# Twenty-eight resident expert blocks as three products of rounded parts and rests, in place of four-pass fp32

### What does this kernel compute?

```python
def chunk_fn(args):
    xc, ic, gc = args
    uc = jnp.take(u_tab, ic, axis=0)
    a = jnp.einsum('cd,ckd->ck', xc, uc)
    wgt = gc * jax.nn.gelu(a, approximate=False)
    vc = jnp.take(v_tab, ic, axis=0)
    return jnp.einsum('ck,ckd->cd', wgt, vc)
```

### What does the change do?

Blocks 0 to 3 of a layer's v stage stay as they were. Blocks 4 to 31 are multiplied as hi x hi, hi x lo and lo x hi: ScalarE rounds the v block and the weights, GpSimd takes the rest of the v block, VectorE that of the weights, each up to two blocks ahead. The parts of v go into `w_hi` and `w_lo`; from block 16 on, where `w_hi` receives gates, they go into `h_hi`, `h_lo` and `w_lo`. GpSimd's gathers of this stretch are placed between its subtractions. All eight first v loads are issued before the wait for the stored weights (`a_stored`), which moves behind block 16, and the load of the second layer's keys moves behind block 8.

```diff
@@ -110,6 +110,8 @@
 assert TAIL_STEPS <= TAIL
 assert PER_EIGHT * (TURN // 8) % UVBUFS == 0
 WBUFS = 4
+WHOLE = 4
+SPLIT = RES - WHOLE
 
 
 WORK = 20336
@@ -357,6 +359,18 @@
         assert M0["v0"] % RING == M0["v1"] % RING == M0["w1"] % RING
         v_slots = [raw[:, (M0["v0"] + j) % RING, :] for j in range(RING)] + [
             work[:, 4096 + n * D:4096 + (n + 1) * D] for n in range(RING)]
+
+        def v_parts(j, v0):
+
+            if j < SPAN:
+                return w_hi[:, (v0 + j) % RING, :], w_lo[:, (v0 + j) % RING, :]
+            if j % RING < 2:
+                return tuple(h[:, j % RING * D:(j % RING + 1) * D] for h in h_flat)
+            at = v0 + 2 * (j % RING - 2)
+            return w_lo[:, at % RING, :], w_lo[:, (at + 1) % RING, :]
+
+        h_flat = tuple(h[:, :, :].rearrange("p k t -> p (k t)") for h in (h_hi, h_lo))
+        f_hi, f_lo = (h[:, 2 * D:3 * D].rearrange("p (a t) -> p a t", a=RING) for h in h_flat)
         g_in = tuple(t[:, :, :].rearrange("p r d -> p (r d)").bitcast(F32).rearrange("p (c x) -> p c x", c=NCHUNK)
                      for t in (w_hi, w_lo))
 
@@ -370,6 +384,10 @@
         first_loaded = sem("first_loaded")
         mod_raw = [sem(f"mod_raw{j}") for j in range(MOD_SLOTS)]
         raw_ready = [sem(f"raw_ready{j}") for j in range(RING)]
+        v_high = sem("v_high")
+        v_low = sem("v_low")
+        f_high = sem("f_high")
+        f_low = sem("f_low")
         v_ready = [sem(f"v_ready{j}") for j in range(2 * RING)]
         consts_ready = sem("consts_ready")
         pads_ready = sem("pads_ready")
@@ -562,21 +580,22 @@
 
                     sp.dma_start(v_slots[at % len(v_slots)], one(io[name], n)).then_inc(v_ready[at % len(v_slots)], 16)
 
+                for s in range(2):
+                    sp.wait_ge(g_stored[s], 16 * (layer + 1) * (NCHUNK // 2))
                 for j in range(RING):
                     sp.wait_ge(lo_ready, R0[name] + j - RING + 1)
                     load_v(j, j)
-                for s in range(2):
-                    sp.wait_ge(g_stored[s], 16 * (layer + 1) * (NCHUNK // 2))
-                    sp.wait_ge(a_stored[s], 16 * (layer + 1) * (SPILL // 4))
-                for j in range(RING, 2 * RING):
-                    load_v(j, j)
-                if layer == 0:
-                    sp.wait_ge(s_done, HS)
-                    sp.dma_start(keys[:, :, :], io["keys"][1]).then_inc(keys_loaded, 16)
+                    load_v(RING + j, RING + j)
 
                 for j in range(RES):
                     sp.wait_ge(block_done, v0 + j + 1)
                     load_v(j + 2 * RING, j)
+                    if layer == 0 and j == SPAN // 2:
+                        sp.wait_ge(s_done, HS)
+                        sp.dma_start(keys[:, :, :], io["keys"][1]).then_inc(keys_loaded, 16)
+                    if j == SPAN:
+                        for s in range(2):
+                            sp.wait_ge(a_stored[s], 16 * (layer + 1) * (SPILL // 4))
                     if j - SPAN in PIECE_AT:
                         n = PIECE_AT.index(j - SPAN)
                         gates(0, 0, n)
@@ -726,6 +745,15 @@
                     low(R0[u] + b, M0[u] + b)
                     tail = b - (UBLOCKS + EARLY + GBLOCKS)
                     for _ in range(TAIL_AT.count(tail) if tail >= 0 else b % 2 == 0 and b >= UBLOCKS + EARLY):
+                        gather(layer, q)
+                        q += 1
+                for j in range(RES):
+                    if j >= WHOLE:
+                        hi, lo = v_parts(j, M0[f"v{layer}"])
+                        pool.wait_ge(v_high, layer * SPLIT + j - WHOLE + 1)
+                        nc.gpsimd.tensor_tensor(lo, v_slots[j % (2 * RING)], hi.bitcast(F32),
+                                                ALU.subtract).then_inc(v_low, 1)
+                    if j % 8 in SLOT_AT:
                         gather(layer, q)
                         q += 1
                 for q in range(q, SLOTS):
@@ -1055,6 +1083,19 @@
 
                 v0 = M0[f"v{layer}"]
 
+                def v_operands(j):
+
+                    s = j % (2 * RING)
+                    act.wait_ge(v_ready[s], 16 * ((layer * N_KEYS + j) // (2 * RING) + 1))
+                    act.wait_ge(block_done, v0 + j - RING + 1)
+                    nc.scalar.activation(v_parts(j, v0)[0], v_slots[s], ACT.Copy).then_inc(v_high, 1)
+
+                def f_operands(j):
+
+                    act.wait_ge(res_taken, (layer + 1) * GBLOCKS)
+                    act.wait_ge(block_done, v0 + j - RING + 1)
+                    nc.scalar.activation(f_hi[:, j % RING, :], res[:, j, :], ACT.Copy).then_inc(f_high, 1)
+
                 def beside(i, last):
                     for j in range(8):
                         if j % 2 and not last:
@@ -1066,9 +1107,14 @@
                             weight(i, PER_EIGHT, TABLE_STEPS + TAIL_STEPS + RES // 8 * PER_EIGHT
                                    + SLOT_AT.index(j))
 
-                with act.Fori(0, RES // 8) as i:
-                    for n in range(PER_EIGHT):
-                        weight(i, PER_EIGHT, TABLE_STEPS + TAIL_STEPS + n)
+                n = TABLE_STEPS + TAIL_STEPS
+                for j in range(RES):
+                    if WHOLE <= j + LEAD < RES:
+                        v_operands(j + LEAD)
+                        f_operands(j + LEAD)
+                    if j % 8 in SLOT_AT:
+                        weight(0, 0, n)
+                        n += 1
                 with act.Fori(0, SPILL // 8 - 1) as i:
                     beside(i, False)
                 beside(SPILL // 8 - 1, True)
@@ -1500,8 +1546,16 @@
                         step(layer, i, PER_EIGHT * (TURN // 8),
                              TABLE_STEPS + TAIL_STEPS + j // 8 * PER_EIGHT + SLOT_AT.index(j % 8))
 
+                def f_rest(j):
+
+                    dve.wait_ge(f_high, layer * SPLIT + j - WHOLE + 1)
+                    dve.wait_ge(block_done, v0 + j - RING + 1)
+                    tt(f_lo[:, j % RING, :], res[:, j, :], f_hi[:, j % RING, :].bitcast(F32),
+                       ALU.subtract).then_inc(f_low, 1)
+
                 for j in range(RES):
-                    dve.wait_ge(block_done, v0 + j - WBUFS + 1)
+                    if WHOLE <= j + LEAD < RES:
+                        f_rest(j + LEAD)
                     slot_at(0, j)
 
                 def turn(i, final):
@@ -1884,10 +1938,22 @@
                     pe.wait_ge(w_ready, i * 8 + (layer * SPILL + j + 1))
                     block_of(v_slots[s], wf[:, j % WBUFS, :], final=final)
 
-                for j in range(RES):
-                    s = j % (2 * RING)
-                    pe.wait_ge(v_ready[s], 16 * ((layer * N_KEYS + j) // (2 * RING) + 1))
-                    block_of(v_slots[s], res[:, j, :], first=j == 0)
+                for j in range(WHOLE):
+                    pe.wait_ge(v_ready[j], 16 * (layer * N_KEYS // (2 * RING) + 1))
+                    block_of(v_slots[j], res[:, j, :], first=j == 0)
+                for j in range(WHOLE, RES):
+                    hi, lo = v_parts(j, v0)
+                    a_hi, a_lo = f_hi[:, j % RING, :], f_lo[:, j % RING, :]
+                    pe.wait_ge(v_low, layer * SPLIT + j - WHOLE + 1)
+                    pe.wait_ge(f_low, layer * SPLIT + j - WHOLE + 1)
+                    for half in range(2):
+                        for t in range(ND_TILES):
+                            out = ps[:, Y_DENSE[NT - ND_TILES + t] + half, :]
+                            cols, rows = slice(t * P, (t + 1) * P), slice(half * 512, (half + 1) * 512)
+                            mm(out, a_hi[:, cols], hi[:, rows], start=False, stop=False)
+                            mm(out, a_hi[:, cols], lo[:, rows], start=False, stop=False)
+                            last = mm(out, a_lo[:, cols], hi[:, rows], start=False, stop=False)
+                    last.then_inc(block_done, 1)
                 with pe.Fori(0, SPILL // 8 - 1) as i:
                     for j in range(8):
                         spilled(i, j)
```

### Where does the old version spend its time?

How to read it: one execution, slowest core, us unless ns; L and a number is a source line. 1 busy time by engine, 2 the same in 40 slices (tenths; PEclk the granted TensorE clock), 3 DMA queues, 4 the chain that set the end, 5 groups by cost and what they waited for, 6 DMA issues and landing times.

```text
span 2387.5 us, 38263 instructions
## 1 busy us (share of the span) xinstructions
PE 2286.5 (96%) x12229; PEld 1692.4 (71%) x12229; DVE 1504.9 (63%) x3608; ACT 859.1 (36%) x1683; POOL 1121.1 (47%) x673
## 2 busy tenths in 40 slices
PE   6999999999999999999989789999999999999997
PEld 4777899999996444444477589999999954444443
DVE  3344688888844445555569747988887454555555
ACT  3344345666653000000054444666665510000002
POOL 2513468777795111111159434887777931111110
PEclk8999999999999999999999999999999999999999
DMA  8727746999999999999822023589999999999993
GB/s 330 293 91 274 279 141 216 343 370 366 366 401 396 386 406 402 412 414 414 334 80 79 27 89 105 180 271 365 369 365 367 394 400 405 406 399 405 413 414 160
DMA packets 182073, 735.76 MB, mean 308 GB/s; under 512 B 20432, under 2 KB 21712, under 8 KB 146768
## 3 DMA queue, kind: packets, MB, share of 16 engines
q1 hardware_dynamic: 116016, 392.47, 44.0%
q0 software_dynamic: 36864, 268.45, 28.5%
q10 hardware_dynamic: 29088, 73.54, 7.8%
HBM read 682.35 MB, written 52.04 MB: 308 GB/s over the span
## 4 chain that ended last, share of the span: by engine, by line
PE 76%; DMA 8%; POOL 7%; DVE 5%; ACT 2%; issue 1%; SPq 1%; ACTq 0%; DVEq 0%; POOLq 0%
PE ps L1874 31%; PE ps L1582 11%; PE ps L1583 11%; PE ps L1584 11%; POOL w_lo L624 5%; PE ps L1859 5%; DMA w_hi<-g_dram 3%; DMA w_lo<-g_dram 2%; DMA raw<-in_u 2%; DVE ps L1302 2%; PE ps L1629 2%; PE ps L1795 1%; DMA raw<-in_v 1%; PE ps L1622 1%; DMA keys<-in_mod_w 1%
## 5 line engine op out<-in xcount | busy, mean ns | idle before, releaser
L624 POOL TENSOR_TENSOR w_lo<-raw,w_hi 128x1024 fp32r<-128x1024 f32 x330 | 790.7, 2402 | 501.0 <-ACT w_hi L751 500.0
L1582 PE MATMUL ps<-h_hi,w_hi 128*128 128x256 f32 (+1 forms) x2560 | 770.1, 301 | 12.1 <-POOL w_lo L624 11.6
L1584 PE MATMUL ps<-h_hi,w_lo 128*128 128x256 f32 (+1 forms) x2560 | 751.1, 293 | 0.0
L1583 PE MATMUL ps<-h_lo,w_hi 128*128 128x256 f32 (+1 forms) x2560 | 751.0, 293 | 0.0
L1582 PEld LDWEIGHTS ps<-h_hi,w_hi 128*128 128x128 f32 x2560 | 488.9, 191 | 34.2 <-POOL w_lo L624 19.9
L1583 PEld LDWEIGHTS ps<-h_lo,w_hi 128*128 128x128 f32 x2560 | 489.4, 191 | 0.0
L1584 PEld LDWEIGHTS ps<-h_hi,w_lo 128*128 128x128 f32 x2560 | 488.6, 191 | 0.0
L1874 PE MATMUL ps<-raw,work 128*128 128x512 f32 x1024 | 449.1, 597 | 11.3 <-DVE work L1516 5.9
L1874 PE MATMUL ps<-work 128*128 128x512 f32 x1024 | 445.9, 593 | 0.1
L1874 PEld LDWEIGHTS ps<-raw,work 128*128 128x128 f32 x1024 | 194.8, 191 | 260.8 <-issue 240.5
L751 ACT ACTIVATE w_hi<-raw 128x1024 fp32r<-128x1024 f32 x330 | 347.3, 1055 | 87.5 <-DMA raw<-in_u 29.2
(11 more groups left out here) (206 smaller groups left out, 2527.3 us busy)
## 6 DMA issues: line engine op xcount, KB each, us to landing
raw<-in_u SPq DMA_DIRECT2D x256, 512.0 KB, 5.2
raw<-in_v SPq DMA_DIRECT2D x128, 512.0 KB, 13.8
work<-in_v SPq DMA_DIRECT2D x128, 512.0 KB, 10.7
a_dram<-ga ACTq DMA_DIRECT2D x96, 256.0 KB, 6.9
g_dram<-work ACTq DMA_DIRECT2D x16, 1536.0 KB, 9.9
work<-in_mod_w SPq DMA_DIRECT2D x45, 512.0 KB, 6.9
hots<-in_mod_w SPq DMA_DIRECT2D x44, 512.0 KB, 6.5
work<-a_dram ACTq DMA_DIRECT2D x88, 256.0 KB, 8.2
```

The costliest lines, as they stand in the source:

```text
L624: nc.gpsimd.tensor_tensor(w_lo[:, m % RING, :], raw[:, m % RING, :], w_hi[:, m % RING, :].bitcast(F32), ALU.subtract).then_inc(lo_ready, 1)
L1582: mm(out, w_hi[:, s, cols], h_hi[:, k, first:], start=n == 0, stop=False)
L1583: mm(out, w_hi[:, s, cols], h_lo[:, k, first:], start=False, stop=False)
L1584: last = mm(out, w_lo[:, s, cols], h_hi[:, k, first:], start=False, stop=n == KC - 1)
```

### How long did it take before?

| | before |
|---|---|
| median of 3 runs | 2386.19 us (2383.09 to 2392.66) |
| the profiled execution | 2389.27 us, span 2387.5 us |
| TensorE matmul busy | 2286.5 us, 96% |
| VectorE busy | 1504.9 us, 63% |
| GpSimd busy | 1121.1 us, 47% |
| ScalarE busy | 859.1 us, 36% |
| read from HBM / written | 682.35 MB / 52.04 MB |
| mean granted clock of TensorE | 0.984 |

### What was expected?

The prediction took the full DMA engines as the bound, above GpSimd's pace, so only their slack could be won: 5 to 8 us a layer, 13 us in all, giving 2,373 us, 8 times in 10 between 2,358 and 2,390.

### Did it help?

New time over old: 1.0268, so slower.

| | before | after |
|---|---|---|
| median | 2388.18 us (2383.09 to 2392.66, 4 runs) | 2462.38 us (2431.01 to 2468.08, 4 runs) |
| ratio | | 1.0268, 95% interval 1.0229 to 1.0306 |
| span of the profiled execution | 2387.5 us | 2460.3 us |

The change made the kernel 2.7% slower. The ratio compares means of the fast runs, the four before and 2462.14, 2431.01 and 2462.61 us after; 2468.08 us counts as slow and is left out. Why one run after took 31 us less than the others was not looked into. In the profile after, L1953 to L1955 are the three products of a rounded v block, L1928 the four-pass blocks, L1091 and L1097 ScalarE's rounding of v and of the weights, L754 GpSimd's rest of v, L1553 VectorE's rest of the weights, L661 the gather, and L1499 and L1491 the dot product and the weighted sum on the gathered rows.

What follows compares the result with a forecast made beforehand.

Steps and rivals of the forecast that it cites:

- GpSimd paces the stretch at 3.0 us a block: Rounded blocks 4 to 31: GpSimd's 2.40 us subtraction plus 0.6 us of gathers a block sets the pace, not TensorE.
- 0.4 us in 56 blocks: Rounded blocks of both layers: saving per block at GpSimd's 3.0 us against 3.4 us in four-pass fp32, put at 23 us.
- TensorE needs 2.6 to 2.8 us for a rounded block: Rounded blocks: 12 matmuls of 512 columns at 0.22 to 0.24 us each, against 3.4 us for a four-pass block.
- The DMA engines are full, so most of the saving can't be had: First layer's v stage: 178.13 MB in 440 us at 405 GB/s; the same bytes need 429 us at 415 GB/s.
- the DMA's slack: Both v stages: dips in transfer rate and the last ten microseconds can be won, 5 to 8 us a layer, 13 in all.
- The early request may save the 4.4 us wait: First layer's v stage: asking for v earlier may remove TensorE's 4.4 us wait for v.
- The way to the other side: Gathers behind GpSimd's subtractions come late, transfers idle in blocks 0 to 31, blocks 32 to 127 can't catch up: about 2,398 us.

### Why was the prediction wrong?

**The measured outcome.** The kernel went from 2388.18 to 2462.38 us where 2373 us was forecast, with 2390 as the upper bound. The loss is 74 us by the medians; of the 72.8 us between the profiled runs 64.6 lie in the first 36 blocks of the two v stages, the stretch that was changed and four blocks behind it. The main cause: VectorE's subtraction of the weights' rest reads two inputs from SBUF and is held until GpSimd's subtractions, 2.4 us each and often two in a row, are over. It took 3.03 us on average, and 0.41 us where it overlapped none of them. VectorE then frees the gathered rows late, and GpSimd's next gather and subtraction wait for that. With the second input of VectorE's subtraction moved to PSUM (values of the same size, so the rests are not the right ones) and nothing else changed, it took 0.42 us and the kernel 2380.79 us: 82 us less than 2462.38, more than the whole loss.

The Trainium skill, "SBUF — State Buffer", section "Who interferes with whom", states that VectorE and GpSimd share one pair of SBUF ports as an exclusive lock, and that a VectorE instruction with two SBUF inputs contends with a GpSimd instruction that reads SBUF, while one with at most one SBUF input outside the two-port modes doesn't. The traces agree: 3.03 us with two SBUF inputs, 0.42 us with one. That it is GpSimd's reading and not its writing that counts, no run here shows.

**The step that failed: "GpSimd paces the stretch at 3.0 us a block".** The sum took GpSimd's subtraction and gathers as what ends last. It priced TensorE, GpSimd and the DMA engines, gave VectorE's new subtraction no term and no reason for that, and let VectorE and GpSimd work side by side. A row for it would not have helped by itself: the nearest in the trace before, 0.42 us for a 128x256 product, comes from the blocks behind the first 32, where GpSimd only issues gathers, and with 1.6 us for the gathered rows it would have kept VectorE busy for 2.0 us of a block. Priced as the trace after shows it, VectorE needs 3.02 us for the rest and five eighths of 1.21 + 0.08 + 1.28 us, 1.6 us, for the rows: 4.6 us a block, and 4.7 us were measured. GpSimd's own pace was right: 3.03 us a block with VectorE's second input in PSUM. That the mix of subtractions and gathers kept GpSimd 95% busy at the end of the projection was read rightly too, but VectorE's large instructions there read one input from PSUM and were not held. (0.4 us in 56 blocks is 22 us, not 23; nothing hangs on it.)

**"TensorE needs 2.6 to 2.8 us for a rounded block": right.** With GpSimd's subtraction cut to 64 columns the first twelve rounded blocks came every 2.76 us, against 3.43 us in four-pass fp32 before.

**"The DMA engines are full, so most of the saving can't be had": right.** With GpSimd's subtraction cut to 64 columns TensorE could have saved 3.43 - 2.76 = 0.67 us a block, 38 us in 56 blocks (an estimate), and the kernel took 2374.7 us, a ratio of 0.994 (0.9919 to 0.996), 13 us less: the DMA engines were at a share of 1.00 to 1.02 and 405 to 415 GB/s, and TensorE was busy 39.2 of 48 us from 808 to 856 us. The 5 to 8 us a layer that the sum put down as the DMA's slack can be compared with the v stages: there they were 7 and 9 us shorter than before. With both engines' full subtractions and VectorE's second input in PSUM they were 7 and 2 us shorter, and the kernel 0.3% faster (ratio 0.9969, 0.9953 to 0.9985), 8 us: the forecast of 13 us less was too high even without the wait.

**"The early request may save the 4.4 us wait": hardly.** 2.4 us of that wait stayed, and alone the early request gave 2384.42 us, a ratio of 0.9987 (0.997 to 1.0003).

**The way to the other side, "gathers come late, the transfers idle and the spilled stretch can't catch up", 2398 us: half right.** The DMA share did fall, to 0.73 and 269 GB/s between 808 and 856 us, and the blocks from 36 on made nothing good; they took 5.8 us more in two layers. But the gathers were late because VectorE, held in its subtraction, freed their rows late, not because they stood behind GpSimd's subtractions: with VectorE's second input in PSUM they stood in the same order and the DMA share was 1.02 in the same window. That way gave a loss of about 10 us; 74 us were measured.

### What carries over to other kernels?

Before work is given to VectorE beside a GpSimd that is busy with arithmetic, look at where its inputs lie: with two in SBUF it waited for whole GpSimd instructions here (3.03 us), with one in PSUM it didn't (0.42 us). Take a duration only from a stretch in which the other engine does what it will do in the new place. And a faster product is worth no more than the DMA engines leave: here TensorE could have been spared 38 us, and even with GpSimd's rests all but left out the kernel gained 0.6%. Of the kernels with rounded parts that kept the whole computation none was faster than the kernel before; the best, with both rests on GpSimd, took 2399.68 us.

### What did the runs show of the hardware?

- In the kernel after the held engine is always VectorE; GpSimd's 56 subtractions took 2.34 to 2.42 us. One of VectorE's started at 804.33 us, ahead of GpSimd's subtraction at 804.93 us but during a GpSimd gather (803.96 to 804.91 us), and waited through both subtractions that followed, 5.56 us. The same page of the Trainium skill, in the same section, says that the issue order decides who blocks; in this trace that fits only if the gather already had the ports.
- A gather alone delays VectorE's subtraction a little: with GpSimd's subtraction cut to 64 columns, 27 of VectorE's overlapped a gather and no subtraction of GpSimd, ended within 0.02 us of the gather's end and took up to 0.58 us, against 0.42 to 0.43 us for those that overlapped nothing. No run took the gathers away.
- Cutting VectorE's held subtraction to a sixteenth of its data took its mean from 3.02 to 2.69 us only.
- TensorE's granted clock was 1.00 from 808 to 856 us before and 0.84 after: behind a gap of 3.2 us that ended at 807.3 us the 512-column rounded matmuls came every 0.43 us, 1.2 GHz, instead of every 0.23 us at 2.4 GHz. How much of the loss came back to the path that way was not measured apart; with VectorE's wait gone (second input in PSUM) the granted clock was 1.00 and 0.96 in the two windows from 760 to 856 us.
